# Reordering normalisation and gate work on four engines, in the opening and in the first FFN stage of each layer

**Trace summary.** The page is one execution under the profiler, slowest core; times in us unless marked ns, Lnnn a source line. Parts: engine busy times, 40 slices in busy tenths (PEclk is TensorE's granted clock), DMA queues, the critical chain, the costliest instruction groups (busy, mean ns, idle before and its releaser), DMA issues.

```text
span 3265.3 us, 42970 instructions
## 1 busy us (share of the span) xinstructions
PE 3197.8 (98%) x17564; PEld 2728.6 (84%) x17564; DVE 1510.2 (46%) x3067; ACT 936.5 (29%) x1814; POOL 919.6 (28%) x653
## 2 busy tenths in 40 slices
PE   9999999999999999999999999999999999999997
PEld 8888887888888888888878888878888888888886
DVE  6766657253333333323687666562623333333335
ACT  5433444351111111111344334454411111111112
POOL 2111113553222222222442121135522222222223
PEclk9999999999999999999999999999999999999998
DMA  3111002131111111111321111121311111111112
GB/s 145 51 50 49 28 29 84 74 129 52 39 39 39 40 39 39 34 38 45 122 88 36 55 44 36 46 95 64 111 52 39 39 39 33 39 39 39 39 52 103
DMA packets 50483, 184.29 MB, mean 56 GB/s; under 512 B 8048, under 2 KB 11760, under 8 KB 46832
## 3 DMA queue, kind: packets, MB, share of 16 engines
q1 hardware_dynamic: 47984, 173.68, 15.8%
q10 hardware_dynamic: 2304, 7.87, 0.6%
HBM read 144.81 MB, written 28.84 MB: 53 GB/s over the span
## 4 chain that ended last, share of the span: by engine, by line
PE 87%; DVE 8%; issue 1%; DMA 1%; ACT 1%; SPq 1%; POOL 0%; POOLq 0%; DVEq 0%; ACTq 0%
PE PS L1779 26%; PE PS L1781 25%; PE PS L1780 25%; PE PS L1931 3%; PE PS L1900 3%; PE PS L1915 2%; DVE XL L1376 1%; DVE PT L1541 1%; DVE ACC L1369 1%; DVE ACC L1372 1%; DVE YO L1372 1%; PE PS L1816 1%; DVE YO L1369 1%; SPq L638 1%; DMA SW<-Rq 1%
## 5 line engine op out<-in xcount | busy, mean ns | idle before, releaser
L1779 PE MATMUL PS<-XH,WH 128*128 128x512 f32 (+1 forms) x3648 | 1326.7, 364 | 14.5 <-DVE XL L1376 4.4
L1781 PE MATMUL PS<-XH,WL 128*128 128x512 f32 (+1 forms) x3648 | 1300.0, 356 | 0.0
L1780 PE MATMUL PS<-XL,WH 128*128 128x512 f32 (+1 forms) x3648 | 1299.0, 356 | 0.0
L1779 PEld LDWEIGHTS PS<-XH,WH 128*128 128x128 f32 x3648 | 693.4, 190 | 137.9 <-issue 20.5
L1781 PEld LDWEIGHTS PS<-XH,WL 128*128 128x128 f32 x3648 | 693.0, 190 | 100.7
L1780 PEld LDWEIGHTS PS<-XL,WH 128*128 128x128 f32 x3648 | 694.1, 190 | 92.0
L808 POOL TENSOR_TENSOR WL<-RAW,WH 128x1024 fp32r<-128x1024 f32 x193 | 461.6, 2412 | 363.2 <-ACT WH L987 363.2
L831 POOL TENSOR_TENSOR SG<-SG,RS 128x512 f32<-128x512 f32 x132 | 147.2, 1115 | 993.0 <-ACT SG L1126 993.0
L1611 DVE TENSOR_TENSOR ACC<-ACC,PS 128x512 f32<-128x512 f32 (+1 forms) x480 | 286.3, 599 | 244.3 <-PE PS L1781 243.1
L1779 PE MATMUL PS<-HH,WH 128*128 128x512 f32 (+1 forms) x1056 | 378.9, 359 | 11.0 <-DVE ACC L1611 9.5
L1781 PE MATMUL PS<-HH,WL 128*128 128x512 f32 (+1 forms) x1056 | 378.5, 358 | 0.0
(11 more groups left out here) (123 smaller groups left out, 3026.4 us busy)
## 6 DMA issues: line engine op xcount, KB each, us to landing
RAW<-w_in SPq DMA_DIRECT2D x48, 512.0 KB, 3.6
RAW<-w_gate SPq DMA_DIRECT2D x44, 512.0 KB, 3.5
RAW<-w_up SPq DMA_DIRECT2D x44, 512.0 KB, 3.4
RAW<-w_down SPq DMA_DIRECT2D x44, 512.0 KB, 3.8
X<-parked SPq DMA_DIRECT2D x6, 2048.0 KB, 7.3
RAW<-w_out SPq DMA_DIRECT2D x16, 512.0 KB, 4.3
parked<-YO SPq DMA_DIRECT2D x4, 2048.0 KB, 6.6
mixed<-YB ACTq DMA_DIRECT2D x8, 640.0 KB, 2.9
```

The source lines that it names most:

```text
L1779: nc.tensor.matmul(out, wh, xh, start=first, stop=False)
L1780: nc.tensor.matmul(out, wh, xl, start=False, stop=False)
L1781: return nc.tensor.matmul(out, wl, xh, start=False, stop=last)
```

**Old kernel.**

- device time, median of 3: 3264.08 us (3263.44 to 3267.22)
- profiled execution: 3267.22 us, span 3265.3 us
- granted clock of TensorE, mean: 0.993
- TensorE matmul busy: 3197.8 us (98% of the span)
- VectorE / ScalarE / GpSimd busy: 46% / 29% / 28%
- the chain that ended last: PE 87%, DVE 8%, issue 1%, DMA 1%, ACT 1%

**Computes.**

```python
def rmsnorm(x, g):
    xf = x.astype(jnp.float32)
    y = xf * lax.rsqrt(jnp.mean(xf * xf, axis=-1, keepdims=True) + RMS_EPS)
    return (y * g.astype(jnp.float32)).astype(x.dtype)

def encoder_layer(x, ...):
    hn = rmsnorm(x, g_pre_mix)
    proj = hn @ w_in                                  # 1024 -> 3072, cut into q, k, v and gates
    ...                                               # dilated, neighbourhood and convolution mixers
    mixed = jnp.concatenate([y_dil, y_na, y_conv], axis=-1) @ w_out
    x = x + rmsnorm(mixed, g_post_mix)
    hf = rmsnorm(x, g_pre_ffn)
    f = (jax.nn.silu(hf @ w_gate) * (hf @ w_up)) @ w_down     # 1024 -> 2816 -> 1024
    return x + rmsnorm(f, g_post_ffn)
```

**Patch.** Four lists of work are put in another order; no instruction is added or taken away.

- TensorE, opening: the sum over the squares of x in c1 moves from behind the q projection of c1 to its middle (`total` puts it after the first four of eight tiles).
- ScalarE, opening: the rounding of the q weights moves ahead of the rounding of the last two input tiles of c0.
- First FFN stage of each layer: VectorE makes all nine steps of c2 before `hidden(L, 0, 0)` and `gate(L, 1, 0)`, which stood after the fifth. ScalarE makes `hidden_high(L, 0, 0)` and `silu(L, 1, 0)` after all eight tiles of c2, not after the fifth, and the last two squares of x in c2 behind `hidden_high(L, 0, 1)`. GpSimd scales the gate of c1 (`scaled_gate(L, 0, 1)`) after the addition of tile 4, ahead of the rest of the additions of c2.

```diff
@@ GpSimd, first FFN stage
                 scaled_gate(L, 1, 0)
-                for k in range(KT):
+                for k in range(5):
                     add(e, "x", 2, k)
                 scaled_gate(L, 0, 1)
+                for k in range(5, KT):
+                    add(e, "x", 2, k)
                 invert(e, "x", 2)
@@ ScalarE, opening
             for k in range(KT):
                 first_high(0, k)
-            high((0, "q", 0))
-            high((0, "v", 0))
+                if k in (5, 7):
+                    high((0, "q" if k == 5 else "v", 0))
@@ ScalarE, first FFN stage
-                    if k == 4:
-                        hidden_high(L, 0, 0)
-                        silu(L, 1, 0)
+                hidden_high(L, 0, 0)
+                silu(L, 1, 0)
                 mean(e, "x", 1)
                 hidden_high(L, 1, 0)
                 keep(e, "x", 1)
                 for k in range(3):
                     square_new(e, 2, k)
                 silu(L, 0, 1)
-                for k in range(3, KT):
+                for k in range(3, 6):
                     square_new(e, 2, k)
                 hidden_high(L, 0, 1)
+                for k in range(6, KT):
+                    square_new(e, 2, k)
                 mean(e, "x", 2)
@@ VectorE, first FFN stage
                 gate(L, 0, 0)
-                for k in range(5):
+                for k in range(KT + 1):
                     step(e, 2, k)
                 hidden(L, 0, 0)
                 gate(L, 1, 0)
-                for k in range(5, KT + 1):
-                    step(e, 2, k)
                 hidden(L, 1, 0)
@@ TensorE, opening
                     first_projection(L, "k", 1, (e, "x", 0))
-                    first_projection(L, "q", 1)
-                    sum_squares(e, "x", 1)
+                    first_projection(L, "q", 1, total=(e, "x", 1))
                     first_projection(L, "v", 1, (e, "x", 1))
```

**Forecast.** TensorE, busy 98% of the span, was taken as the bound, so only new waits count. The opening's +1.5 us and the FFN stages' +8 us gave near +9.5 us: 3273 us, range 3266 to 3279.

**Outcome.** The edit cost 0.52% of the run time.

The changed kernel takes 3281.01 us (3279.85 to 3283.94) against 3263.76 us (3262.52 to 3267.22) of the kernel before in the same comparison: ratio 1.0052, 95% interval 1.0035 to 1.0069, about 17 us slower. The two profiled executions lie 13.3 us apart (spans 3278.6 and 3265.3 us); the one of before was the slowest of its four. In these two traces the opening comes to 5.7 us more and the first FFN stage to 5.9 us more in each layer, 17.5 us together; some 4 us are given back in stretches that the change does not touch.

A forecast was written before the change was run, and what follows sets the result against it.

The forecast's parts named there:

- The FFN term: First FFN stage: spread of c1 2 us later, last squares of c2 about 2 us more; +4 us a layer, +8 us.
- The opening: Opening: TensorE waits about 2 us for the sum of c1, part of the 0.9 us wait before c2's sum goes; +1.5 us.
- The way to the other side: First FFN stage: hidden product, gate, mean as early as before, only the opening's loss left; about 3265.5 us, same 0.32.

**Why the prediction had the direction right and the size wrong.**

The forecast was 3273 us, a loss of 9.5 us, between 3266 and 3279 us; the time is 3281.01 us, 17 us more than before and beyond the range.

**The main cause of the loss.** The new order in the first FFN stage makes TensorE, which has next to no gaps otherwise, wait twice in each layer, and behind most of these waits its clock is granted at half for some microseconds. With the edits of the FFN stage and the old opening the kernel took 3279.68 us against 3265.44 us, 14.2 us more (ratio 1.0041, 1.0027 to 1.0055). The two halves of these edits add up to nearly the same: VectorE's steps ahead of the hidden product alone 3271.05 us against 3264.62 us (+6.4 us), the last squares behind the rounding of the hidden product of c1 alone 3272.87 us against 3264.62 us (+8.3 us).

**The waits were forecast nearly right in sum, and one of them in the wrong place.** The prediction held that the steps push back the hidden product of c0, which frees a PSUM bank, and all that hangs on it, so that the spread of c1 comes 2 us late, and that the last squares of c2 come 2 us late behind GpSimd's scaling: 4 us a layer. In the changed kernel TensorE waited 1.27 us ahead of the sum of c2, and with the squares moved alone 1.80 and 2.11 us. The hidden product was to end only 0.7 us after TensorE needs its bank (716.5 against 715.8 us), with the loss showing at the spread; TensorE waited 2.15 us for it, and for the spread not at all, or 0.8 to 0.9 us in the two traces in which the clock stayed at full speed ahead of it (the FFN-stage edits alone, and the waits filled with matmuls). With the waits filled by matmuls whose results nobody reads, so that the clock stayed at full speed, the stage was 4.6 us a layer longer than before.

**The step that failed: a wait was priced by its own length.** The FFN term was put at 8 us and measured 14.2 us. The sum had no term for the clock behind a wait. In the changed kernel the 3.5 us behind the wait for the hidden product ran at a granted clock of 0.52, and 3.1 us behind the sum of c2 at 0.50, with 512-column matmuls 0.43 us apart instead of 0.23 us. The Trainium skill, "TensorE: Matmul & The Clock Gate", Part 1, says that "the default state is throttled, and activity releases the throttle"; the trace agrees, as the clock read 1.00 in both places once the waits were filled with matmuls. By the granted clock of whole executions, 0.9920 with the FFN-stage edits alone, 0.9940 before and 0.9942 with the waits filled, the lower clock is worth some 6 us of the 14.2 us, an estimate that leaves about 8 us for the waits. Single traces show less: the stage is 5.9 us a layer longer in the changed kernel and 6.8 us in the mean with the FFN-stage edits alone, against 4.6 us with the waits filled, so 1.3 and 2.2 us a layer are the clock's. The filled kernel lost 11.7 us where the changed one lost 17.3 us, but those intervals overlap. So the missing term is the clock, and its size lies between some 3 and 6 us.

**A smaller miss inside the waits: the steps were priced in the wrong company.** The prediction took over the 5.0 us that the last steps of c2 (five to eight) had taken, nearly all of it after GpSimd's additions of squares had ended. Moved ahead, they run while GpSimd adds squares: two operations of a step took 1.52 and 1.40 us there, and 0.47 and 0.43 us after GpSimd had ended. So the hidden product came 6.4 us later instead of 5.0 us. The Trainium skill, "GPSIMD Engine Reference", section 1 (Specifications), says that GpSimd's SBUF interfaces are shared with VectorE, with contention for VectorE instructions that have two SBUF inputs; both operations have two, and the trace agrees. In the kernel before, those additions (709.3 to 714.1 us) ran beside the hidden product and a gate, which read one input from PSUM, and these took 0.68 us each, as they do without GpSimd.

**The opening was put at +1.5 us, and its size is not settled.** The sum of c1 moved alone gave 3267.67 us against 3265.44 us (ratio 1.0008, 0.9999 to 1.0018), with the wait of 1.8 us that was forecast as about 2 us. Rounding the q weights early was held to free nothing, which it did not, but the sum had no term for what it delays: ScalarE waited 1.1 to 1.7 us for the transfer with two input tiles behind it. Alone it changed no time beyond the scatter (3264.75 us against 3265.44 us, 0.9991 to 1.0009). In the trace of the changed kernel TensorE waited 2.14 us for the first of these tiles and then ran 3.4 us at a granted clock of 0.50, and the whole opening was 5.7 us longer than before. How much of that the executions have on average is open, as the times of the changed kernel and of the FFN-stage edits alone overlap.

**The way to the other side.** The case for no change, that the hidden product and the gate come as early as before and the squares stay ahead of TensorE, did not occur: both were late in both layers.

**What to carry to other kernels.**

Where one engine has no gaps, find in the trace what it is just in time for, and read a reordering by whether it delays that: here a hidden product that frees a PSUM bank and a sum that had no slack. A new wait of TensorE is to be priced with the clock behind it: waits of 1.8 and 2.1 us came to 3.5 and 5.1 us in the two layers when the squares were moved alone. Work that is moved next to another engine's work takes the time that such work takes there (1.5 us beside GpSimd's additions), not the time of its old place (0.45 us).

**What the runs showed of the hardware.**

Waits of only 1.3 to 2.2 us, in a TensorE otherwise busy for 98% of the span, were followed by stretches at half clock, in ten of the twelve cases that the first FFN stages of four kernels show, but not in all: behind a wait of 2.15 us for the hidden product the granted clock was 0.52 in the changed kernel and 1.00 with the FFN-stage edits alone. Even behind the 0.90 us wait in the opening of the kernel before, a stretch at 0.50 came 2.5 us later.

The same program has executions that differ by several microseconds: 21 of the kernel before ran from 3261.28 to 3267.75 us. The clock goes with it: the six with a mean granted clock of 0.995 took 3263.4 us in the mean, the six with 0.992 or 0.993 took 3266.0 us. That the clock is all of the difference is not shown.

In the first FFN stage of the changed kernel, VectorE's operations on 128x256 elements with two inputs in SBUF took 1.4 to 1.6 us beside GpSimd's additions and 0.4 to 0.5 us without.
